# A two-block network on one core: the products of constants behind ten sums of the norms are taken out

### Which function is being tuned?

```python
def rmsnorm(x, g):
    y = x * lax.rsqrt(jnp.mean(x * x, axis=-1, keepdims=True) + NORM_EPS)
    return y * g

def modulate(h, g, shift, scale):
    return rmsnorm(h, g) * (1 + scale) + shift

def half_ffn(h, m, off, g, w_gu, w_down):
    y = modulate(h, g, m[off], m[off + 1])
    return h + 0.5 * m[off + 2] * swiglu(y, w_gu, w_down)

def _layer_norm(x, g, b):
    mu = jnp.mean(x, axis=-1, keepdims=True)
    var = jnp.mean(jnp.square(x - mu), axis=-1, keepdims=True)
    return (x - mu) * lax.rsqrt(var + LN_EPS) * g + b
...
# first block, each of two layers: half_ffn, modulate + mixer, half_ffn
# second block, each of two layers:
x = _layer_norm(ALPHA * x + mix, ln1_g[l], ln1_b[l])
x = _layer_norm(ALPHA * x + ffn, ln2_g[l], ln2_b[l])
```

### What was edited?

The helper and its two calls are taken out. Nothing that is read later is computed by them, and no other engine's program is touched.

```diff
-            def idle_products(n):
-
-                for _ in range(n):
-                    mm(ps[:, 7, 0:P], ones[:], blk[:], start=True, stop=True)
-
             def sums_behind(name, segs=1):
...
                     if g == groups - 1:
                         last.then_inc(*step(f"pe.{name}_sum"))
-                        idle_products(12)
...
                 last.then_inc(*step(f"pe.{name}_var"))
-                idle_products(12)
```

### Where does the old version spend its time?

How to read it: one execution, slowest core, us unless ns; L and a number is a source line. 1 busy time by engine, 2 the same in 40 slices (tenths; PEclk the granted TensorE clock), 3 DMA queues, 4 the chain that set the end, 5 groups by cost and what they waited for, 6 DMA issues and landing times.

```text
span 3303.5 us, 64967 instructions
## 1 busy us (share of the span) xinstructions
PE 3195.9 (97%) x28282; PEld 2874.2 (87%) x28282; DVE 2169.4 (66%) x4656; ACT 542.0 (16%) x1073; POOL 172.2 (5%) x200
## 2 busy tenths in 40 slices
PE   7999999899999899999999999999999999999998
PEld 4888445588888799999889999999999999999998
DVE  6886347666676377676647657676667576776675
ACT  2000010234433110110121011122110102120111
POOL 1000000122222000000000000000000000000000
PEclk9999999999999899999999999999999999999999
DMA  7455555100000144444334465333444443334343
GB/s 287 178 220 220 223 211 221 44 6 6 7 6 7 51 160 173 154 171 174 131 129 171 173 209 183 117 127 136 162 158 175 147 160 116 128 122 166 136 171 115
DMA packets 69230, 466.48 MB, mean 141 GB/s; under 512 B 7296, under 2 KB 9984, under 8 KB 16217
## 3 DMA queue, kind: packets, MB, share of 16 engines
q1 hardware_dynamic: 51696, 368.07, 31.2%
q0 software_dynamic: 12192, 87.04, 7.0%
q10 hardware_dynamic: 5065, 7.27, 0.7%
HBM read 456.59 MB, written 5.77 MB: 140 GB/s over the span
## 4 chain that ended last, share of the span: by engine, by line
PE 91%; DVE 6%; ACT 2%; issue 1%; DMA 0%; POOL 0%; ACTq 0%; DVEq 0%; POOLq 0%
PE ps L776 31%; PE ps L1229 18%; PE ps L831 8%; PE ps L671 8%; PE ps L1380 4%; PE ps L855 4%; PE ps L906 1%; PE ps L893 1%; PE ps L912 1%; PE ps L1248 1%; PE ps L1303 1%; PE ps L1174 1%; PE ps L1278 1%; PE ps L953 1%; PE ps L1006 1%; PE ps L1355 1%
## 5 line engine op out<-in xcount | busy, mean ns | idle before, releaser
L776 PE MATMUL ps<-arena 128*128 128x128 f32 x4400 | 519.1, 275 | 0.0
L776 PEld LDWEIGHTS ps<-arena 128*128 128x128 f32 x4400 | 505.0, 192 | 0.0
L776 PE MATMUL ps<-arena,ring 128*128 128x128 f32 x2200 | 275.0, 275 | 0.0
L1825 DVE TENSOR_TENSOR arena<-arena,ps 128x256 f32<-128x256 f32 x146 | 61.5, 421 | 311.2 <-ACT arena L1431 285.3
L776 PEld LDWEIGHTS ps<-arena,ring 128*128 128x128 f32 x2200 | 260.9, 192 | 0.5
L1950 DVE CUSTOM_DVE_ANT_0 arena<-arena,vec 128x1024 f32<-128x1024 f32 x168 | 206.6, 1280 | 1.7 <-DMA arena<-in_ada_t 1.7
L1229 PE MATMUL ps<-y,arena 128*128 128x128 f32 x1584 | 193.3, 276 | 0.6 <-DVE y L2439 0.6
L1229 PEld LDWEIGHTS ps<-y,arena 128*128 128x128 f32 x1584 | 184.6, 192 | 4.8 <-issue 3.4
L1790 DVE TENSOR_TENSOR arena<-ring 128x512 f32<-128x512 f32 (+1 forms) x170 | 113.9, 670 | 60.0 <-DMA ring<-in_w_f_down 32.5
L671 PE MATMUL ps<-arena,ring 128*128 128x512 f32 x352 | 152.2, 592 | 0.0
L671 PEld LDWEIGHTS ps<-arena,ring 128*128 128x128 f32 x352 | 66.9, 190 | 83.8 <-issue 83.7
(11 more groups left out here) (393 smaller groups left out, 5871.5 us busy)
## 6 DMA issues: line engine op xcount, KB each, us to landing
ring<-in_w_f_gu SPq DMA_DIRECT2D x88, 1024.0 KB, 4.8
arena<-in_ada_t POOLq DMA_DIRECT2D x72, 1024.0 KB, 5.2
ring<-in_w_fx_gu SPq DMA_DIRECT2D x44, 1024.0 KB, 4.8
ring<-in_w_f_down SPq DMA_DIRECT2D x36, 1024.0 KB, 4.8
ring<-in_w_fx_down SPq DMA_DIRECT2D x24, 1024.0 KB, 4.8
ring<-in_w_qk_a SPq DMA_DIRECT2D x18, 1024.0 KB, 4.8
ring<-in_w_qk_r SPq DMA_DIRECT2D x16, 1024.0 KB, 4.8
ring<-in_w_v_r SPq DMA_DIRECT2D x16, 1024.0 KB, 4.8
```

The lines of the kernel that those rows point to most:

```text
L776: last = mm(out, weights[number][:, j * P:(j + 1) * P], inputs[number](base + j), start=(s.opens and j == 0 and number in (1, 5)), stop=(s ...
```

### What were the times without the change?

| What | Before |
|---|---|
| Median of three runs | 3303.49 us |
| The profiled execution's own time, beside its span | 3305.29 us, 3303.5 us |
| PE busy (matmul) | 3195.9 us, 97% |
| DVE busy, ACT busy | 2169.4 us, 542.0 us |
| Granted clock of TensorE, mean over the span | 0.989 |
| Chain that ended last | PE 91%, DVE 6%, ACT 2% |
| The constants' products (L698) | 240 matmul instructions, 24 at each of ten places |
| TensorE idle right after them, at n1 | 3.60 us |
| the same at n2, n3, n4, n5 | 0.83, 0.92, 0.92, 0.92 us |
| the same at two of the layer norms (2388 us, 2609 us) | 0.83, 0.83 us |

### Faster or slower?

About level: a run takes 0.26% more time than it did.

The changed kernel takes 3314.26 us (median of seven runs, 3309.75 to 3314.55), against 3305.88 us of the kernel before in the same session: a ratio of 1.0026, with an interval of 1.0014 to 1.0038. The profiled execution took 3312.36 us, 7.1 us more in its span than the one before. TensorE has less to do and the kernel is longer.

A forecast was written before the change was run, and what follows sets the result against it. TensorE was taken to bound the kernel, waiting at norms for ScalarE and VectorE. A gain of about zero and five or six clock falls at about 1.3 us, 7.5 us slower, gave 3311 us, range 3302 to 3320 us.

The forecast's parts named there:

- That the products hold nothing up: At n2 the products take 2.84 us and TensorE still idles 0.83 us behind them; removing them brings no product forward.
- That the fall costs less than half of its time: Behind a norm, a fall of some 6.0 us costs under half, since the first products wait for the tiles anyway.
- The number of falls: Clock falls expected at five or six of seven places: n2 to n5 and three of the layer norms.
- The price of one: Each clock fall behind a norm costs between 0.5 and 2.0 us, taken as about 1.3 us.
- The strongest other side: In most stretches the clock does not fall, or returns while products still wait; time stays 3304 us; chance 0.42 within 0.2%.

### Why was the prediction right?

The prediction was that the kernel becomes slightly slower, 3311 us in a range of 3302 to 3320; it measured 3314.26 us against 3305.88 us, a ratio of 1.0026 (1.0014 to 1.0038). The forecast added 7.5 us, the measurement 8.4 us.

**The main cause.** n1 to n6 are the norms of the first block, in order. Without the constants' products TensorE stands idle for about 3.5 us behind a norm's sum instead of 0.8 to 0.9 us (2.5 us at n6). Its granted clock falls from 1.00 to 0.50 in that stretch or up to 1.8 us behind it, and part of the products that follow runs at 1.2 GHz. In the profiles the clock fell at eight places out of eight, for 3.4 or 6.8 us each, and the eight stages grew by 8.94 us together; outside them the profiled executions differ by -1.9 us, most of it from falls in places that the change does not touch. Over the six profiles, a fall followed at each of 24 places without the full products and at none of 24 places with them (n2 to n6 and the first three layer norms; falls that began ahead of the products are not counted). And it is so beyond the profiles: the mean granted clock was 0.983 or 0.984 in all seven executions of the changed kernel, and 0.988 to 0.992 in 35 executions of the kernel before. With the products replaced by as many of two columns each, the kernel took 3313.06 us against 3303.51 us and showed the same eight falls, although the records of those products filled the waits. With the products left out only in the first block, the falls came at n2 to n6, those stages grew by 6.96 us, and the kernel took 3308.35 us.

**That the products hold nothing up** was right. TensorE resumes 4.63 us after the last sum of n2 began, against 4.64 us before: the first tile of the norm sets that, not TensorE.

**That the fall costs less than half of its time** was right, and it is the step that matters most. Added up over the whole span in stretches of 1 us, TensorE spent 71.2 us at 1.2 GHz before and 109.3 us after. Half of the added 38.1 us would be 19 us; the span grew by 7.1 us. While a norm's tiles still arrive, the products wait for them at either clock. At n1 the changed kernel has a fall of 6.8 us that ends before the last tile; with that wait filled by 25 products the fall was gone, and the stage took 102.86 us all the same, so that fall was free. The Trainium skill, page "TensorE: Matmul & The Clock Gate", section "HAM oscillation — how this bites in real kernels", prices such falls at half of the time spent throttled; here the measurement is well below that, and it decides.

**The number of falls** was too low: five or six of seven places were expected, and n6 was left out because two small matmuls follow its sum. All eight fell. At n6 those two leave 2.5 us idle behind them, and the clock was at 1.2 GHz for 6.8 us in the changed kernel.

**The price of one** was 1.3 us in the forecast, with 0.5 to 2.0 us as bounds, and 8.94 / 8 = 1.1 us in the profiles, from 0.16 to 2.65 us. The bounds of 0.5 and 2.0 us were worked out as 0.6 us for the first 16 products and 1.4 us for 2.8 us behind them; those 0.6 us are counted twice (6.0 - 3.8 leaves 2.2 us, not 2.8), so the upper bound should have been 1.7 us. They were taken from one place and failed at others, because the price depends on when the fall comes. By the profiles, only what lies behind the norm's last tile is paid, at half of its length. At n5 the fall ended 0.14 us behind the last tile (1716.56 against 1716.42 us) and cost 0.16 us; in the kernel without the first block's products it ended 3.5 us behind it, half of which is 1.74 us, and cost 1.75 us. At n2, n3 and the three layer norms that half is within 0.1 us of the price. At n6 a wait of 0.61 us for VectorE, which TensorE had before, hid that much more. At n4 the products are 256 columns wide. A tile is two matmul instructions of 0.22 us there (32 take 7.07 us in the dense stretches of the same line), and the next tile comes 0.41 us later (ScalarE hands over eight in 3.30 us at n2), so TensorE has no slack. There all 5.4 us of the fall behind TensorE's resumption are paid, half of which is 2.69 us, and it cost 2.65 us (2.58 and 2.61 us in two further kernels without full products there). The forecast had the reason, that the first products wait for their tiles, but not this dependence.

The two misses worked against each other, too few falls at too high a price, and that the sum of 7.5 us came out near 8.94 us is in part luck.

**The strongest other side**, that the clock does not fall or that the falls are hidden, is out for the whole change but true for parts. At n5 the fall was over almost as the last tile came, and cost 0.16 us. The kernel without the products behind the four variances took 3303.91 us against 3303.51: it shows three falls of 3.4 us, stages longer by 2.5 us in all, and a time that cannot be told from the kernel before (1.0002, 0.9993 to 1.0010).

### What carries over to other kernels?

Matmuls that compute nothing can be worth their place: look at what TensorE does in the stretch behind a wait and at the granted clock there before they are taken for waste. Price such a stretch by the products behind it. As long as they wait for arriving tiles, a fall of the clock is free (n1 in the changed kernel, 0 us); what is left of it behind the last tile costs half of its length (n2, 0.69 us); and where each tile brings as much work as the time to the next (n4, 2.65 us), half of all that lies behind the resumption is paid. Whether a filler does its work is read from the granted clock, not from the busy row: two-column products filled the row, and the clock fell at every place all the same.

### What did the runs show of the hardware that was not expected?

- A busy TensorE in the records is not one that keeps its clock. Twelve products of two columns show 3.08 us of matmul records at n4, and twelve of 128 columns 2.84 us at n2; the clock fell with the first at all eight places, and with the second at none of them, unless the fall had begun ahead of the products. The Trainium skill, page "TensorE: Matmul & The Clock Gate", section "What's actually happening", says that the clock has two levels and is set by how busy TensorE has recently been. The trace agrees on the two levels, 1.00 and 0.50; but in the kernel with the two-column products TensorE's records are busy for 19.39 of 21 us around n2, and the clock fell there.
- The same place can fall for a different time in another kernel: n5 had 3.4 us at 1.2 GHz in the changed kernel and 6.8 us in the one without the first block's products, which cost 0.16 and 1.75 us.
- Falls also come and go where nothing was changed. At 1672 us the kernel before has one, and the changed kernel, with the same products and the same idle times of 1.11 and 1.02 us there, has none. Such falls go with much of the scatter. The stage from n1's resumption to the first product of the first mixer's output took 627.7 us in the profile with 31 us at 1.2 GHz between 500 and 1120 us, 629.9 and 630.2 us in two with 34 and 38 us, and 633.1 to 633.4 us in three with 44 to 48 us. The kernel before itself ranged from 3297.63 to 3308.33 us, by 10.7 us, where the change is worth 8.4. Why a fall comes at one execution of such a place and not at another stays open.
